# The loads of the late modulation tiles on GpSimd's queue instead of SyncE's

## The chip, the cores and the metric

The kernel runs on 8 cores of one Trainium2 chip, the same program on every core with its own data and without traffic between the cores. The metric is the device time in microseconds of the slowest core. A core has TensorE (PE), VectorE (DVE), ScalarE (ACT), GpSimd (POOL) and SyncE (SP, which here only issues transfers and waits), an SBUF and 16 DMA engines, which all queues of the core share.

## The reference

One layer of a transformer block with two mixers side by side: a differential attention and a gated linear recurrence in both directions. 512 tokens and 256 context tokens of width 2048, 8 heads of each mixer, float32. Cut to what matters here:

```python
m = (silu(cond) @ w_ada + b).reshape(6, 2048)    # sh1, sc1, gt1, sh2, sc2, gt2
p = modulate(h, sh1, sc1) @ w_in                 # attention q k v; recurrence q zf zb i g
mixed = concat(da_output(diff_attend(...)), hg_output(scan forward + scan backward))
h = layer_norm(ALPHA * h + gt1 * (mixed @ w_out))
u = modulate(h, sh2, sc2)
out = layer_norm(ALPHA * h + gt2 * (relu(u @ w_ff1) ** 2 @ w_ff2))
```

The first two of the six modulation vectors (shift and scale of the input) are needed before anything else. The other four, 2 x 2048 x 2048 weights for each pair, are needed only from the first layer norm on. They are the **late tiles**.

## The kernel before

Every core computes 64 of the 512 tokens, and for them the keys, values and recurrent states over all tokens. Weights come as **chunks** of 128 x 1024 float32 (512 KB). ACT copies a chunk into a rounded high part (`split_hi`, L1011), DVE subtracts to get the low part (`split_lo`, L1316), and PE multiplies high and low parts in three passes. In the stages up to the values a chunk lands in one of two buffers `raw` (L51), the split parts in a ring of three slots `w2` (L54).

The stages, in order of time in the profiled execution:

- Start, to about 163 us: the early modulation (`adar`), the modulated input (`xst`, loaded by ACT's queue, modulated by POOL, split by ACT and DVE), first chunks.
- Heads, to about 640 us. `ORDER` (`_order`, L72) lists the chunks: six **stripes** per head (two each of the recurrence's gate ZF, its gate ZB and the attention's keys K, over all tokens) and, between them, the six **own** chunks of the next head (over the core's own tokens). Each stripe has two slots e, in which ACT and DVE do the gate chains, rope, softmax and scans of the present and the last head (`slot`, L1148 and L1590).
- Values, 32 steps to about 841 us: `gathered` (L866) multiplies the attention maps (16 steps), then the recurrence's maps (16 steps), with the input, `valued` (L885) the result with the value weights. In the second half SP also loads the first chunks of the output projection ahead, into the buffers `rawb`, as the slabs of the input come free.
- Output projection, layer norm, the two feed-forward products, second layer norm.

The late tiles are 128 pieces of 128 x 1024 (512 KB each, `wada_late`), in two buffers `adab`. DVE multiplies a tile with `silrow` and sums it along the row in one instruction (`ada_sum`, L1637, the instruction L1644), which raises `ada_summed`. Where the sums stand in DVE's program is written out by hand: `ada_turns` gives the slots (6 turns in the first head, 11 in heads 1 to 6, 8 in the last), `ada_own` four more behind own chunks (in heads 1 to 6, so 15 turns each), `ADA_STEPS` (L116) one or two in each of the last 16 steps of the values, 24 in all. SP loads tiles 0 and 1 behind the first chunks, as soon as `silrow_full` tells that the buffers' earlier content is used; then its program follows the same order: for every sum it waits until the sum is done and loads the tile after next into the same buffer.

```python
def ada_next():
    t = next(turns)
    if t + 2 < ADA_TURNS:
        sp.wait_ge(S["ada_summed"], t + 1)
        ada_load(t + 2)
```

Between these, SP loads the chunks: chunk m + 2 when chunk m is split (`lo_ready`, L529 is the load). DVE's order inside a chunk is the split of a later chunk first, then the slot and the sums. All of SP's loads go through one queue (q1), those of ACT through q10, those of POOL through q0, of the kind software_dynamic.

POOL does little: it modulates x (L651), loads the tables cs, before and the masks (L656 to L658), clears a few buffers (the last are qz, L663), adds up levels of the recurrence in the values (L668 to L680), loads xo (L683) when all late tiles are summed, and does three operations of the first layer norm.

ACT's gate chain of ZB (`gate_chain(h - 1, 1)`, L1191) stands behind the last own chunk of a head in the kernel before; the diff doesn't touch it.

## Time and profile before

| What | Before |
|---|---|
| Device time, median of 3 runs | 1323.44 us |
| Runs | 1317.60, 1323.44, 1334.89 us |
| The profiled execution's own time | 1317.43 us |
| Span of its slowest core, core 7 | 1315.6 us (the eight: 1301.3 to 1315.6) |
| PE, DVE, ACT, POOL busy | 84%, 78%, 51%, 6% of the span |
| HBM | 337.27 MB read, 257 GB/s over the span |
| Chain that ended last | DVE 29%, DMA 29%, PE 25%, issue 6%, ACT 5%, DVEq 4% |
| of it, landings of late tiles (`adab<-wada_late`) | 7% |
| DVE's idle ahead of the sums (L1644) | 45.2 us, 44.8 of it until a late tile landed |
| DMA queues, share of 16 engines | q1 (SP) 78.7%, q10 (ACT) 1.6%, q0 (POOL) 0.3% |

The profiled execution is one run; its own time is 0.5% below the median of the runs. The times of the rows are counted from the span's start on core 7. A busy PE of 84% over the whole span hides that the stages have different limits, so the rows below are taken by stretch.

### The profile page before, as it was taken

The numbers are of one execution on the slowest core, as the hardware profiler recorded it, in microseconds if no ns is written. First come the engines' busy times: TensorE is split into PE (matmuls) and PEld (weight loads), VectorE is DVE, ScalarE is ACT, GpSimd is POOL, SyncE is SP. The second block draws the span as 40 slices with busy tenths as digits, with TensorE's granted clock in tenths as the row PEclk, the third lists the DMA queues.
The fourth block names the chain that finished last, engine by engine and source line by source line (L and its number), as shares of the span: only waits on it lengthen the run. The fifth ranks groups of instructions, "written<-read, shape, count | busy, mean of one in ns | idle before, by whom it ended". The sixth has DMA issues, their size and how long they took to land.

```text
span 1315.6 us, 14982 instructions; the slowest of 8 cores (1301.3 to 1315.6 us)
## 1 busy us (share of the span) xinstructions
PE 1104.4 (84%) x5262; PEld 844.8 (64%) x5262; DVE 1029.1 (78%) x1393; ACT 673.3 (51%) x840; POOL 73.1 (6%) x70
## 2 busy tenths in 40 slices
PE   3777889999999999999788988774798987787674
PEld 1222578888888888877677866652655665555553
DVE  4787658787888888776898775598899998787775
ACT  3776534434353443524444422373787876676671
POOL 0233400000000000000050000001000000000000
PEclk8988989999999999999899999797999989898896
DMA  9899755888788787855545789987899999999990
GB/s 276 288 339 334 226 156 172 263 240 256 238 233 253 249 258 250 255 166 173 148 144 130 211 267 320 309 267 255 265 336 333 328 334 339 329 329 337 334 336 27
DMA packets 91753, 338.82 MB, mean 258 GB/s; under 512 B 10512, under 2 KB 10976, under 8 KB 87584
## 3 DMA queue, kind: packets, MB, share of 16 engines
q1 hardware_dynamic: 88560, 329.64, 78.7%
q10 hardware_dynamic: 2720, 6.85, 1.6%
q0 software_dynamic: 400, 1.38, 0.3%
q8 instruction: 43, 0.70, 0.2%
q14 instruction: 30, 0.25, 0.1%
HBM read 337.27 MB, written 0.56 MB: 257 GB/s over the span
## 4 chain that ended last, share of the span: by engine, by line
DVE 29%; DMA 29%; PE 25%; issue 6%; ACT 5%; DVEq 4%; SPq 1%; POOL 0%; ACTq 0%; POOLq 0%
DVE w L1320 15%; PE acc L743 14%; DMA rawb<-wstream 12%; DMA adab<-wada_late 7%; ACT w L1020 4%; DMA raw<-wstream 3%; DVE adab L1644 3%; PE sc L882 3%; DMA xst<-xc 3%; DMA lamv<-small 2%; PE acc L942 1%; DMA raw<-wown 1%; PE qb L761 1%; PE tb L800 1%; DVEq L1575 1%
## 5 line engine op out<-in xcount | busy, mean ns | idle before, releaser
L743 PE MATMUL acc<-x,w 128*128 128x512 f32 (+1 forms) x1920 | 371.4, 352 | 13.4 <-DVE w L1320 8.6
L1320 DVE TENSOR_TENSOR w<-rawb,w 128x1024 fp32r<-128x1024 f32 x266 | 312.8, 1220 | 52.7 <-ACT w L1020 51.3
L743 PEld LDWEIGHTS acc<-x,w 128*128 128x128 f32 x1920 | 308.3, 190 | 63.6 <-issue 13.4
L1020 ACT ACTIVATE w<-rawb 128x1024 fp32r<-128x1024 f32 x266 | 269.4, 1052 | 53.7 <-DMA rawb<-wstream 41.9
L1020 ACT ACTIVATE w<-raw 128x1024 fp32r<-128x1024 f32 (+1 forms) x146 | 152.7, 1051 | 221.3 <-DMA raw<-wown 77.7
L1320 DVE TENSOR_TENSOR w<-raw,w 128x1024 fp32r<-128x1024 f32 (+1 forms) x146 | 176.2, 1215 | 66.7 <-ACT w L1020 66.4
L1644 DVE CUSTOM_DVE_ANT_0 adab<-adab,silrow 128x1024 f32<-128x1024 f32 x128 | 155.9, 1218 | 45.2 <-DMA adab<-wada_late 44.8
L942 PE MATMUL acc<-w,fhl 128*128 128x512 f32 x512 | 146.5, 434 | 27.0 <-DVE w L1320 23.6
L987 PE MATMUL sc<-w,uhl 128*128 128x512 f32 x512 | 143.7, 423 | 24.9 <-DVE uhl L1817 9.9
L942 PEld LDWEIGHTS acc<-w,fhl 128*128 128x128 f32 x512 | 100.5, 207 | 66.3 <-ACT w L1020 27.4
L987 PEld LDWEIGHTS sc<-w,uhl 128*128 128x128 f32 x512 | 96.3, 201 | 71.6 <-issue 30.6
L831 PE MATMUL sc<-w,silc 128*4 128x512 f32 x256 | 82.0, 463 | 47.9 <-DVE w L1402 46.5
L1402 DVE TENSOR_TENSOR w<-adar,w 128x1024 fp32r<-128x1024 f32 x64 | 79.0, 1255 | 30.2 <-ACT w L1049 29.5
L831 PEld LDWEIGHTS sc<-w,silc 128*4 128x4 f32 x256 | 21.1, 93 | 102.8 <-issue 62.8
L1049 ACT ACTIVATE w<-adar 128x1024 fp32r<-128x1024 f32 x64 | 65.3, 1051 | 39.8 <-DMA adar<-wada_early 18.3
L882 PE MATMUL sc<-dah,xk 128*128 128x512 f32 x168 | 47.5, 439 | 9.6 <-ACT xk L1146 7.5
L761 PE MATMUL qb<-w,x 128*128 128x384 f32 (+1 forms) x312 | 54.8, 318 | 0.8 <-ACT w L1020 0.8
L897 PE MATMUL acc<-w,w 128*128 128x256 f32 x256 | 39.6, 300 | 16.9 <-DVE w L1587 16.9
L761 PEld LDWEIGHTS qb<-w,x 128*128 128x128 f32 x312 | 49.7, 190 | 4.1 <-issue 1.1
L897 PEld LDWEIGHTS acc<-w,w 128*128 128x128 f32 x256 | 35.2, 199 | 22.2 <-issue 20.4
L942 PE MATMUL acc<-w,mix 128*128 128x512 f32 x128 | 39.2, 450 | 11.8 <-DVE w L1320 11.7
L882 PEld LDWEIGHTS sc<-dah,xk 128*128 128x128 f32 x168 | 35.4, 217 | 17.7 <-issue 10.2
(238 smaller groups left out, 1065.4 us busy)
## 6 DMA issues: line engine op xcount, KB each, us to landing
rawb<-wstream SPq DMA_DIRECT2D x266, 512.0 KB, 18.4
adab<-wada_late SPq DMA_DIRECT2D x128, 512.0 KB, 5.1
raw<-wstream SPq DMA_DIRECT2D x101, 512.0 KB, 5.7
adar<-wada_early SPq DMA_DIRECT2D x32, 1024.0 KB, 9.4
raw<-wown SPq DMA_DIRECT2D x41, 512.0 KB, 4.9
xst<-xc ACTq DMA_DIRECT2D x16, 384.0 KB, 9.5
xkf<-xt SPq DMA_DIRECT2D x14, 384.0 KB, 5.0
mrow<-rows SPq DMA_DIRECT2D x16, 256.0 KB, 4.5
```

Of the source, the lines that this page charges most:

```text
L743: ins = pe.matmul(bank[:, lo:hi], w2[slot_of(n)][:, w, kk * P:(kk + 1) * P], x2[:, CK * j + kk, lo // OWN:hi // OWN, x, :], start=j == 0 a ...
L761: ins = pe.matmul(qb[:, P * (b0 - 3 * t):P * (b1 - 3 * t)], x2[:, t, A0 // OWN, :, :], w2[slot_of(n)][:, w, P * (b0 - first):P * (b1 - fir ...
L831: ins = pe.matmul(sc[0:4, g % 2 * 512:(g % 2 + 1) * 512], silc4[:, 2 * j + kk, :], w2[ada_ring_at(n) % RING_A][:, w, kk * 512:(kk + 1) * 512],
L882: ins = pe.matmul(bank, slab(i)[:, x, t * P:(t + 1) * P], maps[a][:, t, :], start=p == 0 and t == 0, stop=p == 2 and t == NT_TILES - 1)
L897: ins = pe.matmul(acc_all[:, 2 * HV * h:2 * HV * (h + 1)], y2[m % 2][:, h, :, :], w2[slot_of(n)][:, :, HV * h:HV * (h + 1)], start=i == 0 ...
L942: ins = pe.matmul(acc_all[:, col:col + 512], act, w2[slot_of(n)][:, w, b * 512:(b + 1) * 512], start=first and w == 0, stop=last and w == ...
L987: ins = pe.matmul(sc[:, 0:512], uhl[:, 2 * i + kk, :, :], w2[slot_of(n)][:, w, kk * 512:(kk + 1) * 512], start=i == 0 and kk == 0 and w == ...
L1020: act.activation(whi(slot)[:, 0:width(n)], buf[:, 0:width(n)], ACT.Copy).then_inc(S["hi_ready"], 1)
L1049: act.activation(whi(ada_ring_at(n) % RING_A), adar[t % 4][:, 2 * half:2 * half + 2, :].rearrange("p k n -> p (k n)"), ACT.Copy).then_inc( ...
L1320: tt(wlo(slot)[:, 0:w], raw_of(n)[0][:, 0:w], w2[slot].bitcast(f32)[:, 0, 0:w], ALU.subtract).then_inc(S["lo_ready"], 1)
L1402: tt(wlo(ada_ring_at(n) % RING_A), adar[t % 4][:, 2 * half:2 * half + 2, :].rearrange("p k n -> p (k n)"), w2[ada_ring_at(n) % RING_A].bit ...
L1644: dve.tensor_tensor_reduce(adab[b][:, :], adab[b][:, :], silrow[:, b * 1024:(b + 1) * 1024], 1.0, 0.0, ALU.mult, ALU.add, madd[:, t:t + 1] ...
```

## The change

The loads of the late tiles leave SP's program and go into POOL's. There every load of tile t, from 2 on, waits for the sum of tile t - 2, as before, and nothing else is waited for. Tiles 0 to 105 stand behind POOL's last clearing of qz (the wait for `silrow_full` is gone; POOL has waited for the input by then), tiles 106 to 127 behind its last level sum, ahead of the load of xo. The 24 in the bounds is the number of turns in the values, and the 2 the number of buffers. The sums stay where they are in DVE's program, and SP's loads of chunks keep their order and waits.

```diff
--- before.py
+++ after.py
@@ -547,35 +547,11 @@
                     sp.wait_ge(S["lo_ready"], n - IN_PLACE - RAW_A + 1)
                 load(n)
 
-            turns = iter(range(ADA_TURNS))
-
-            def ada_load(t):
-
-                sp.dma_start(adab[t % 2][:, :], wada_late[t]).then_inc(S[f"ada_loaded{t % 2}"], 16)
-
-            def ada_next():
-
-                t = next(turns)
-                if t + 2 < ADA_TURNS:
-                    sp.wait_ge(S["ada_summed"], t + 1)
-                    ada_load(t + 2)
-
-            sp.wait_ge(S["silrow_full"], 1)
-            for t in range(2):
-                ada_load(t)
             for n in range(STARTED, A_CHUNKS):
                 for m in splits(n):
                     if EARLY + IN_PLACE + RAW_A <= m + RAW_A < A_CHUNKS:
                         sp.wait_ge(S["lo_ready"], m + 1)
                         load(m + RAW_A)
-                kind, h, c = ORDER[n]
-                if kind == "own":
-                    if ada_own(h, c):
-                        ada_next()
-                    continue
-                for e in slots_of(h, c):
-                    for _ in range(ada_turns(h, e)):
-                        ada_next()
 
             def values_load(i):
 
@@ -624,8 +600,6 @@
             for m in range(KT):
                 if m + 2 < KT:
                     values_load(KT + m + 2)
-                for _ in range(ADA_STEPS[KT + m]):
-                    ada_next()
                 for i in range(IN_SLABS + IN_LATE):
                     if rawb_after(i) == m + 1:
                         sp.wait_ge(S["y_full"], KT + m + 1)
@@ -662,6 +636,15 @@
             pool.memset(qz[0][:, :], 0.0)
             pool.memset(qz[1][:, :], 0.0).then_inc(S["zero_ready"], 1)
 
+            def ada_load(t):
+
+                if t > 1:
+                    pool.wait_ge(S["ada_summed"], t - 1)
+                pool.dma_start(adab[t % 2][:, :], wada_late[t]).then_inc(S[f"ada_loaded{t % 2}"], 16)
+
+            for t in range(ADA_TURNS - sum(ADA_STEPS.values()) + 2):
+                ada_load(t)
+
 
             pool.wait_ge(S["t_full"], t_inter(HEADS - 1) + 1)
             for d in range(2):
@@ -679,6 +662,8 @@
                     qh = halves(lfo[d][:, :], l, q)
                     pool.tensor_tensor(qh, qh, total(lfo[d][:, :], l, 1 - q, d).to_broadcast([P, nb, m]), ALU.add).then_inc(S["lev_sum"], 1)
 
+            for t in range(ADA_TURNS - sum(ADA_STEPS.values()) + 2, ADA_TURNS):
+                ada_load(t)
             pool.wait_ge(S["ada_summed"], ADA_TURNS)
             pool.dma_start(xo[:, :, :], xown).then_inc(S["xo_loaded"], 16)
```

## Rows read from the trace of the kernel before

**Rows 1.** Busy us by stretch: PE, PEld, DVE, ACT, POOL; then clock, DMA share, GB/s

```profile
163.00:210.00 47.00, 39.75 (x208) 34.41 (x208) 25.70 (x41) 21.41 (x32) 0.35 (x2) 0.93 0.54 163
210.00:595.00 385.00, 376.33 (x2142) 327.93 (x2142) 316.46 (x558) 153.40 (x233) 0.00 (x0) 1.00 0.78 237
740.00:841.00 101.00, 85.32 (x424) 70.69 (x422) 64.29 (x84) 28.59 (x37) 0.00 (x0) 0.95 0.91 295
367.80:376.60 8.80, 8.39 (x51) 7.33 (x49) 8.26 (x18) 2.80 (x4) 0.00 (x0) 1.00 0.84 244
```

**Rows 2.** Waits from 163 to 640 us: total, times, longest

```profile
PE acc L743 <- DVE w L1320: 8.6, 8, 2.0
```

**Rows 3.** PE in order of time at a last stripe

```profile
378.03 1.18 PE L743 MATMUL acc<-x,w 128*128 128x512 f32 x5 [1.84 <-DVE w L1320]
```

**Rows 4.** DVE in order of time, a head: start, us, instruction, [idle before]

```profile
160.28 2.69 DVE L1320 TENSOR_TENSOR w<-adar,w 128x768 fp32r<-128x768 f32 x3
...
351.55 1.22 DVE L1644 CUSTOM_DVE_ANT_0 adab<-adab,silrow 128x1024 f32<-128x1024 f32 x1
...
358.82 1.23 DVE L1644 CUSTOM_DVE_ANT_0 adab<-adab,silrow 128x1024 f32<-128x1024 f32 x1 [0.84 <-DMA adab<-wada_late]
...
366.61 1.22 DVE L1644 CUSTOM_DVE_ANT_0 adab<-adab,silrow 128x1024 f32<-128x1024 f32 x1 [1.28 <-DMA adab<-wada_late]
```

**Rows 5.** Late tiles, 163 to 640 us: sums, issues (ns), us to landing

```profile
L1644 DVE CUSTOM_DVE_ANT_0 adab<-adab,silrow x104: 1197/1218/1228, 180.9 to 594.0; 128x1024 f32<-128x1024 f32 x104
L554 SPq DMA_DIRECT2D adab<-wada_late x104: 327/328/328, 182.1 to 595.3; - x104
...
DMA to landing us min/median/max: 3.5/4.9/6.8
```

**Rows 6.** Chain of waits, 752 to 842 us: shares by line; first link

```profile
by line: DMA adab<-wada_late 59.8%; DVE adab L1644 17.1%; DVE w L1320 6.4%; DVE gate L1685 3.7%; DVE ors L1676 3.7%; DVE w L1587 2.7%; DVE ybuf L1691 1.3%; DVEq L1684 1.3%; ACT w L1020 1.2%; DVE hv L1678 0.8%; issue 0.8%; DVE gate L1687 0.8
...
755.54 7.41 DMA adab<-wada_late
```

**Rows 7.** Late tiles, 640 to 860 us: sums (ns), us to landing

```profile
L1644 DVE CUSTOM_DVE_ANT_0 adab<-adab,silrow x24: 1211/1224/1227, 735.2 to 840.2; 128x1024 f32<-128x1024 f32 x24
...
DMA to landing us min/median/max: 4.5/6.6/10.5
```

**Rows 8.** SP's queue in order of time: start, us, issue

```profile
147.84 0.90 SPq L554 DMA_DIRECT2D adab<-wada_late  x2
...
345.83 0.33 SPq L554 DMA_DIRECT2D adab<-wada_late  x1
...
352.81 0.33 SPq L554 DMA_DIRECT2D adab<-wada_late  x1
```

**Rows 9.** POOL in order of time

```profile
61.34 3.35 POOL L651 TENSOR_SCALAR xst<-xst,modc 128x256 f32<-128x256 f32 x1
...
157.19 0.56 POOL L651 TENSOR_SCALAR xst<-xst,modc 128x256 f32<-128x256 f32 x1 [3.72 <-DMA xst<-xc]
...
160.67 0.73 POOL L656 DMA_DIRECT2D cs<-const  x1 [2.17 <-DVE x L1397]
...
163.18 0.20 POOL L663 MEMSET qz<- 128x128 f32 x1
...
689.75 0.65 POOL L680 TENSOR_TENSOR lfo<-lfo 128x256 f32<-128x256 f32 x1
841.78 0.55 POOL L683 DMA_DIRECT2D xo<-xown  x1 [151.38 <-DVE madd L1644]
```

**Rows 10.** DMA issues of the span: times, KB each, median us to landing

```profile
xst<-xc ACTq DMA_DIRECT2D x16, 384.0 KB, 9.5
...
cs<-const POOLq DMA_DIRECT2D x1, 512.0 KB, 4.2
xo<-xown POOLq DMA_DIRECT2D x1, 512.0 KB, 8.4
```

**Rows 11.** DMA issues from 345.8 to 346.1 us

```profile
adab<-wada_late SPq DMA_DIRECT2D x1, 512.0 KB, 5.4
```

## The prediction

> **What bounds the kernel now.** I read the busy time by stretch first, because one share over the whole span mixes stages with different limits. From 210 to 595 us, where the heads are projected and most of the late tiles are summed, PE is busy 376.33 of 385 us at a granted clock of 1.00, the upper of its two levels; DVE is busy 316.46 us and the DMA share is 0.78 [rows 1]. So the heads are PE's, with 8.7 us of idle in them, and that idle is the most a better supply could give back there. The list of waits then says who makes that idle: PE waited for a DVE split 8.6 us in 8 places [rows 2]. In the heads this is the last stripe: in the one that I follow below PE starts it at 378.03 after 1.84 us of idle, released by DVE's split [rows 3]. DVE is a servant with 18% of slack, but it works in program order, and at this one place of a head it is late already.
>
> The late tiles are summed by DVE from two buffers. A load of tile t+2 is issued when tile t is summed, so load and sum form a loop: sum (1.22 us [rows 4]), issue, landing, sum. In the heads the landing takes 3.5 us at best, 4.9 in the median, 6.8 at most [rows 5]. From 740 to 841 us, beside the value projections, the picture is another one: PE 85.32 of 101 us, DVE 64.29, DMA share 0.91 [rows 1]. Of the 90 us of the chain of waits from 752 to 842 us 59.8%, 54 us, are landings of late tiles [rows 6], in seven links of 7.7 us in the mean (the first is 7.41). Over all loads of that stretch the median is 6.6, the ends 4.5 and 10.5 [rows 7]. There the loop itself is the limit.
>
> So the change touches a loop that is nearly tight in the heads and the limit in the values. The question is what it adds to one turn of the loop, from the end of a sum to the landing of the tile after next. I call that delta.
>
> **The change part by part.**
>
> *Taken from SP:* 126 waits and 128 issues of 0.33 us [rows 8]. SP waits for DVE in the order in which DVE works: the split of a chunk, then the sums, then the next split. A wait for a sum thus never holds a chunk load back behind something that comes later on DVE, and taking it away frees no load in the heads. I cost it at nothing there; what hides it is DVE's own order, and without that cover it would be worth at most the 0.33 us of an issue per turn. In the values SP also loads weights ahead (rawb) whenever PE has finished a gathered product. Those loads stood behind the second sum of a step and now go ahead of its late tile. That makes a deeper SP queue, not a shorter chain.
>
> *The first two tiles* are issued at 147.84 now [rows 8], in the middle of the start, and would come behind POOL's last qz memset at 163.18 [rows 9]. The first sum starts at 180.9 [rows 5], 17 us later, so they aren't missed. Their 1 MB leaves the way of the loads of x: POOL waited 3.72 us for one until 157.19 [rows 9]. PE had a stripe to work on then, so I take -0.5 us, between nothing and -3.7.
>
> *The last 22 tiles* stand behind POOL's level sums. The last of those starts at 689.75 [rows 9], and the first of these tiles can't be asked for before the sum that starts at 735.2 [rows 7]: no cost, with 45 us of cover. POOL's level sums in turn come behind 106 loads, the last of which is asked for at 595.3 now [rows 5], well ahead of them. The load of xo keeps its wait.
>
> *Added on POOL:* dispatch and generation. SP issues 0.04 us after the sum: 351.55 plus 1.22 is 352.77, the issue stands at 352.81 [rows 4, 8]. The only POOL load that waits for such a sum is xo: the last sum starts at 840.2 and takes 1.22 [rows 7], so it ends at 841.4; the issue stands at 841.78 [rows 9], some 0.35 us later, so +0.3. The landing in a quiet moment: 4.2 us for cs, of the same 512 KB, against 3.5 for SP's quickest [rows 10, 5], +0.7. Together delta would be 1.0 where nothing else moves; I take 0.9, since the quickest of 104 is set against a single load.
>
> The Trainium skill (DMA: Bandwidth & Descriptors, SWDGE vs HWDGE vs iDMA, and its table of latencies) says the same of the direction: descriptors for a GpSimd load are written in software, first byte about 1 us against 0.6. By that figure alone, my estimate from this page, delta would be 0.4 plus the dispatch, 0.7, and the heads below would cost 8 us in place of 11; the trace's own quiet pair says more, and it decides.
>
> *The other loads in flight* change delta too, and here the trace of before shows no direct case. Now a late tile stands in line behind a chunk that was issued before it and ahead of one issued after it. In a second queue it shares with both. The nearest rows: x on ACT's queue beside a deep SP queue took 9.5 us for 384 KB, xo on POOL's 8.4 us beside the rawb stream [rows 10]. In the heads one chunk or none is in flight as a rule, so this can take 0.6 us off (no more standing behind a chunk) or add 0.7 (a chunk issued just after shares instead of standing behind): half of the spread between the best landing and the median, to either side. Ends for delta in the heads: 0.3 and 1.6. I stay at 0.9, nearest to the quiet row, because the DMA engines have 22% of idle there.
>
> *What delta costs in a head.* I follow the one from 345 to 378 us. The load for the sum at 351.55 was issued at 345.83 and landed in 5.4 us, 0.3 us before it was needed [rows 8, 11, 4]. With delta 0.9 this sum is 0.6 late. The sum at 358.82 waited for its tile already (0.84 us), and that tile is asked for by the sum before: 1.5 late. The sum at 366.61 waited too (1.28 us): 2.4 late [rows 4]. From there to the split of the last stripe DVE is busy 8.26 of 8.8 us [rows 1], which gives 0.5 back. The split, and with it PE, is 1.9 us late: 3 delta - 0.8. PE has no idle to make it good. Six heads have this many turns (15 each); I take them alike: 6 x 1.9 = **+11 us**. Delta 0.3 gives 0.1 per head, 1 us; 1.6 gives 4.0 per head, 24 us.
>
> *The values.* Seven links of 7.7 us. The nearest row is xo, 8.4 us, issued at the end of this very stretch; with the dispatch a link becomes 8.7: **+7 us**. Upper end: 9.5 as x had, +0.3: 7 x 2.1 = +15. Lower end: the shortest landing of the stretch, 4.5, would take 20 off, but PE has only 15.7 us of idle there and the DMA engines 9: **-9**.
>
> Sum: 11 + 7 - 0.5 = +17.5. The profiled execution took 1317.4 us, so 1335. The median of the three runs, 1323.4, lies 6 us above it; against that the forecast is **1341 us**, 1.3% slower. A measurement of this kernel tells some 2% from no change, so this would count as the same.
>
> **The rivals.**
>
> *As quick as before, or a little better (0.20).* A late tile no longer stands behind chunks, so that the median landing stays 4.9 in spite of the slower start; delta 0.3 by dispatch alone. Heads +1, values about -5, start -0.5: 1319 us, between 1310 and 1328. For it: landings of up to 10.5 us in the values, where 3.5 has been seen [rows 5, 7]. Against it: xo, with a queue of its own, still took 8.4 us [rows 10].
>
> *Slower by over 2%: the loop becomes the bound of the heads (0.22).* Place: the two-buffer loop from 210 to 595 us. Price: heads and values together 25 delta - 5, which passes 26 us, 2%, at delta 1.3. With delta 1.6 it is 24 us and 7 x 1.6 = 11: +35, 1358 us. For it: 104 issues from 182.1 to 595.3 us [rows 5], 4.0 us each, leave two buffers 7.9 us for a turn of the loop, and it takes 1.2 + 4.9 and the issue now; and the turns are not spread evenly. Against it: the DMA share of 0.78.
>
> *Descriptor writing waits for DVE (0.08).* POOL is held up by something in this trace: a 128x256 operation took 3.35 us at 61.34 [rows 9]. Should the writing of descriptors be held so by DVE, half of those 3.35 us less a normal 0.5 on each load makes delta 2.3: 6 x 6.1 + 7 x 2.4 = +54, 1377 us. Against it: the issue of cs took 0.73 us from 160.67, while DVE ran three two-input splits from 160.28 to 162.97 [rows 9, 4].
> The Trainium skill (SBUF — State Buffer, the box on the "DVE blocks DMA" trap) has this rule for DVE's two-port modes, with a load of 620 ns that takes 3100; under Who interferes with whom it adds that two-input operations were not seen to do it. DVE's splits and sums here have two inputs, and the row of cs agrees with that addition.
>
> *Faster by over 2% (0.04).* It needs 26 us. All of PE's idle in the heads (8.7), the 9 of the values and the 3.7 of the start make 21. Only something that no row shows could do it.
>
> **How the numbers follow.** Forecast 0.46, for itself between 1328 and 1350; as quick 0.20; loop-bound 0.22; held by DVE 0.08; much faster 0.04. Within 2% are the first two, 0.66; slower 0.22 + 0.08 = 0.30; faster 0.04. The range from 1313 to 1364 leaves out the last two cases and the outer parts of the second and third.
>
> **What would show it.** In the trace after: issues of late tiles on POOL of about 0.55 us, 0.3 us behind the sum; landings in the heads of 5.2 to 6 us in the median in place of 4.9; PE's idle ahead of the last stripe of a head near 3.7 us in place of 1.84; the stretch of the heads some 11 us longer; seven longer links in the values. A median landing at or under 4.9, or PE's idle unchanged, makes the step on delta wrong. A shorter stretch of the values makes the step on the second queue wrong: then it was the standing in line that cost, and my nearest row, xo, was no measure for it. POOL issues far above 0.55 us would speak for the lock.

## The result, and the profile after

The changed kernel takes **1346.6 us** in the median of four runs (1345.1 to 1358.9) beside 1325.1 us for the kernel before (a fourth run has joined the three of the table ahead of the prediction): 1.0184 times as long, with an interval of 1.0140 to 1.0229. The forecast was 1341 us, 1.3% slower, in a range of 1313 to 1364. The same pair, measured again later, gave 1.0110 (1.0075 to 1.0145). The forecast lies between the two, and their intervals just meet, at 1.014. Both exclude "no change"; whether the first pair is over 2% slower its interval doesn't tell. Slow executions, most of them with the cores of a die at a lower granted clock, are left out of every ratio.

The page of the changed kernel, profiled at 1347.2 us on core 7: busy time of each engine, two of its queues, the lines of the chain that ended last (shares of the span), and the sums of late tiles (busy us, mean ns | idle ahead of them, what ended it).

```profile
PE 1133.1 (84%) x5262; PEld 867.5 (64%) x5262; DVE 1029.5 (77%) x1393; ACT 674.4 (50%) x840; POOL 137.3 (10%) x198
...
q1 hardware_dynamic: 70128, 262.52, 59.5%
q0 software_dynamic: 18832, 68.49, 16.8%
...
DVE w L1305 15%; PE acc L728 11%; DMA adab<-wada_late 11%; DMA rawb<-wstream 10%; DVE adab L1629 5%; ACT w L1005 3%; DMA raw<-wstream 3%; PE acc L927 3%; DMA xst<-xc 2%; DMA raw<-wown 2%; PE sc L867 2%; DVE g L1489 1%; DMA adar<-wada_early 
...
L1629 DVE CUSTOM_DVE_ANT_0 adab<-adab,silrow 128x1024 f32<-128x1024 f32 x128 | 156.0, 1219 | 66.3 <-DMA adab<-wada_late 66.0
```

Lines have moved by 15: the sums are L1629 now, DVE's split L1305, PE's projection L728. POOL's queue carries 68 MB, 67 of which were SP's. DVE does the same work, 156 us of sums, but waits for late tiles 66.0 us in place of 44.8, and their landings are 11% of the chain in place of 7%. So the loop did get slower. How far that reached the end is read by stretch, on core 7 (that of [rows 1]) and on core 4, where nothing else happened.

Core 7 after, from 210 to 595 and from 212 to 310 us: busy us of PE, PEld, DVE, ACT, POOL; then granted clock, DMA share, GB/s.

```profile
210.00:595.00 385.00, 371.53 (x2021) 324.21 (x2020) 296.21 (x516) 150.70 (x228) 48.56 (x92) 0.94 0.72 227
212.00:310.00 98.00, 97.81 (x483) 86.14 (x482) 73.57 (x132) 34.40 (x53) 11.62 (x22) 0.81 0.67 210
```

The same on core 4, after and then before (the longer stretch alone):

```profile
210.00:595.00 385.00, 372.78 (x2109) 324.55 (x2108) 310.12 (x547) 152.38 (x232) 51.78 (x98) 0.99 0.73 235
212.00:310.00 98.00, 94.72 (x529) 82.19 (x529) 78.75 (x140) 37.91 (x59) 13.21 (x25) 0.98 0.77 235
```

```profile
210.00:595.00 385.00, 379.27 (x2159) 330.54 (x2158) 316.49 (x556) 156.01 (x237) 0.00 (x0) 1.00 0.73 239
```

On core 4 PE is busy for 6.5 us less, at a clock of 0.99 in place of 1.00, and did 2109 instructions in the 385 us instead of 2159, 2.3% less. The DMA share stayed at 0.73, so the DMA engines were no busier. On core 7 there is a second thing in the heads: a clock of 0.94 in place of 1.00 [rows 1], from a stretch of 98 us at 0.81, in which it did 483 instructions where core 4 did 529 in the same 98 us. Core 6 had the stretch too, no core of the profile before did. The spans show whom it hit:

```profile
core 4: 1327.5 us, clock 0.923
...
core 6: 1339.6 us, clock 0.900
core 7: 1345.4 us, clock 0.901
```

The same stretch turned up later on two cores of a kernel that leaves every load on SP's queue (third_values_sp, below), so I don't count it as the change's doing.

The late tiles in the heads on core 4: sums (ns, first and last start), issues, DVE's wait, us to landing; after and then before.

```profile
L643 POOL DMA_DIRECT2D adab<-wada_late x106: 527/528/536, 163.3 to 604.5; - x106
L1629 DVE CUSTOM_DVE_ANT_0 adab<-adab,silrow x104: 1196/1219/1228, 180.7 to 602.9; 128x1024 f32<-128x1024 f32 x104
...
  DMA adab<-wada_late: 30.8, 22
...
DMA to landing us min/median/max: 3.7/4.8/8.2
```

```profile
L1644 DVE CUSTOM_DVE_ANT_0 adab<-adab,silrow x104: 1199/1218/1228, 184.4 to 595.1; 128x1024 f32<-128x1024 f32 x104
L554 SPq DMA_DIRECT2D adab<-wada_late x104: 327/328/431, 185.6 to 596.3; - x104
...
  DMA adab<-wada_late: 12.7, 16
...
DMA to landing us min/median/max: 3.4/4.8/6.3
```

An issue takes 528 ns instead of 328. The time between the starts of the first and the last sum is the length of the heads, 410.7 us before (184.4 to 595.1) and 422.2 after: 11.5 us more. One figure like that from every core makes a table that can be compared between kernels. It gives medians over the 8 cores, in us, from the starts of sums 0, 103, 104 and 127 ("to the end" is from sum 127 on). "Landing" is the mean for the heads and for the values, "waits" DVE's idle ahead of the sums in each, "PE idle" that of the heads. The names from before_again on are those of the experiments.

| Kernel | Heads | Values | To the end | Landing | Waits | PE idle |
|---|---|---|---|---|---|---|
| before | 411.7 | 102.4 | 473.7 | 4.7, 6.4 | 14, 27 | 13.3 |
| before_again | 413.4 | 101.6 | 475.3 | 4.8, 6.3 | 16, 27 | 14.5 |
| after | 425.2 | 108.2 | 477.8 | 5.1, 7.2 | 31, 38 | 20.8 |
| after_again | 418.9 | 107.9 | 476.1 | 5.0, 7.1 | 28, 38 | 17.6 |
| heads_pool | 417.3 | 101.2 | 474.7 | 5.0, 6.3 | 26, 26 | 18.3 |
| values_pool | 412.1 | 106.5 | 473.8 | 4.8, 7.0 | 15, 36 | 13.4 |
| sp_relay | 415.4 | 103.6 | 473.2 | 4.7, 6.3 | 19, 29 | 15.2 |
| pool_small | 414.7 | 103.3 | 473.1 | 4.9, 6.3 | 15, 26 | 14.5 |
| third_heads_pool | 415.0 | 107.4 | 476.3 | 5.4, 7.1 | 10, 37 | 15.7 |
| third_values_pool | 423.0 | 98.4 | 476.8 | 5.1, 8.4 | 30, 10 | 20.7 |
| third_both_pool | 416.0 | 98.7 | 474.9 | 5.4, 8.5 | 12, 9 | 15.1 |
| third_values_sp | 414.4 | 97.5 | 476.2 | 4.8, 7.9 | 16, 4 | 13.2 |
| third_both_sp | 412.7 | 97.3 | 475.0 | 5.1, 7.8 | 5, 4 | 13.0 |

The start is left out: the first sum stands between 180.1 and 182.8 us in all of them. Every stretch that has its late tiles on POOL's queue in two buffers is longer than before, by 4 to 14 us; the others by some 4 at most. Each row is one profiled execution, and heads of the same program differ in them by up to 8 us (heads_pool and after), so a difference of 2 or 3 us between two rows settles nothing. The rows come from four sets of runs; of the three sets of experiments, on three chips, only the last has a profile of the kernel before, before_again.

What DVE and POOL do around one issue, core 7 after, in order of time:

```profile
357.12 1.22 DVE L1629 CUSTOM_DVE_ANT_0 adab<-adab,silrow 128x1024 f32<-128x1024 f32 x1
```

```profile
358.64 0.53 POOL L643 DMA_DIRECT2D adab<-wada_late  x1 [3.91 <-DVE madd L1629]
```

The sum ends at 357.12 + 1.22 = 358.34, POOL issues at 358.64: 0.30 us behind, where SP took 0.04.

In the values, the chain of waits on core 7 from 765 to 866 us, that is [rows 6] after the change: the shares by line, and every landing in it (start, us).

```profile
by line: DMA adab<-wada_late 59.6%; DVE adab L1629 16.4%; DVE w L1305 6.9%; DVE gate L1670 3.3%; DVE ors L1661 3.3%; issue 3.2%; DVE w L1572 3.0%; DVE ybuf L1676 1.1%; DVEq L1669 1.1%; ACT w L1005 1.0%; DVE hv L1663 0.7%; DVE gate L1672 0.7
...
767.77 7.55 DMA adab<-wada_late
...
782.10 8.50 DMA adab<-wada_late
...
792.15 5.39 DMA adab<-wada_late
...
813.65 7.55 DMA adab<-wada_late
...
825.64 8.51 DMA adab<-wada_late
...
838.69 8.96 DMA adab<-wada_late
...
852.07 8.63 DMA adab<-wada_late
...
862.26 5.13 DMA adab<-wada_late
```

Before there were seven such landings, 7.7 us in the mean. Now there are eight, 7.5 us in the mean, each with some 0.3 us of dispatch ahead of it. Over all cores the chain of this stretch has 7.1 landings of 7.2 us before, and 8.1 of 7.8 us after.

### The profile page after: what moved, and what is told of

Read it like the earlier page. It is cut to its first block, busy times and chain, and to the rows that moved or that the text cites. A ratio compares the mean times of both kernels' runs of the same rounds, so it can differ in the third digit from the quotient of the medians.

```text
span 1345.4 us, 14982 instructions; the slowest of 8 cores (1322.2 to 1345.4 us)
## 1 busy us (share of the span) xinstructions
PE 1133.1 (84%) x5262; PEld 867.5 (64%) x5262; DVE 1029.5 (77%) x1393; ACT 674.4 (50%) x840; POOL 137.3 (10%) x198
## 4 chain that ended last, share of the span: by engine, by line
DVE 32%; DMA 29%; PE 20%; issue 9%; ACT 5%; DVEq 4%; SPq 0%; POOL 0%; ACTq 0%; POOLq 0%
DVE w L1305 15%; PE acc L728 11%; DMA adab<-wada_late 11%; DMA rawb<-wstream 10%; DVE adab L1629 5%; ACT w L1005 3%; DMA raw<-wstream 3%; PE acc L927 3%; DMA xst<-xc 2%; DMA raw<-wown 2%; PE sc L867 2%; DVE g L1489 1%; DMA adar<-wada_early 1%; DVEq L1560 1%; DVE xkf L1559 1%
## 5 line engine op out<-in xcount | busy, mean ns | idle before, releaser
L728 PE MATMUL acc<-x,w 128*128 128x512 f32 (+1 forms) x1920 | 387.7, 363 | 16.4 <-DVE w L1305 13.4
L728 PEld LDWEIGHTS acc<-x,w 128*128 128x128 f32 x1920 | 323.6, 199 | 67.5 <-issue 13.1
L1305 DVE TENSOR_TENSOR w<-rawb,w 128x1024 fp32r<-128x1024 f32 x266 | 312.8, 1220 | 54.9 <-ACT w L1005 54.3
L1305 DVE TENSOR_TENSOR w<-raw,w 128x1024 fp32r<-128x1024 f32 (+1 forms) x146 | 176.0, 1213 | 78.9 <-ACT w L1005 78.3
L1629 DVE CUSTOM_DVE_ANT_0 adab<-adab,silrow 128x1024 f32<-128x1024 f32 x128 | 156.0, 1219 | 66.3 <-DMA adab<-wada_late 66.0
L927 PE MATMUL acc<-w,fhl 128*128 128x512 f32 x512 | 149.4, 441 | 23.1 <-DVE w L1305 21.0
L972 PE MATMUL sc<-w,uhl 128*128 128x512 f32 x512 | 146.5, 429 | 25.3 <-DVE uhl L1802 10.3
L972 PEld LDWEIGHTS sc<-w,uhl 128*128 128x128 f32 x512 | 97.5, 203 | 73.2 <-issue 31.8
L643 POOL DMA_DIRECT2D adab<-wada_late x128 | 67.8, 530 | 536.2 <-DVE madd L1629 536.2
L746 PE MATMUL qb<-w,x 128*128 128x384 f32 (+1 forms) x312 | 57.9, 331 | 1.9 <-ACT qc L1095 1.4
L746 PEld LDWEIGHTS qb<-w,x 128*128 128x128 f32 x312 | 52.4, 202 | 6.1 <-issue 3.6
L882 PE MATMUL acc<-w,w 128*128 128x256 f32 x256 | 39.4, 298 | 14.5 <-DVE w L1572 14.5
L1206 ACT ACTIVATE w<-sc 128x512 fp32r<-128x512 f32 x32 | 19.1, 596 | 58.3 <-PE sc L867 58.2
```

What stands on the lines that cost most here:

```text
L643: pool.dma_start(adab[t % 2][:, :], wada_late[t]).then_inc(S[f"ada_loaded{t % 2}"], 16)
L728: ins = pe.matmul(bank[:, lo:hi], w2[slot_of(n)][:, w, kk * P:(kk + 1) * P], x2[:, CK * j + kk, lo // OWN:hi // OWN, x, :], start=j == 0 a ...
L746: ins = pe.matmul(qb[:, P * (b0 - 3 * t):P * (b1 - 3 * t)], x2[:, t, A0 // OWN, :, :], w2[slot_of(n)][:, w, P * (b0 - first):P * (b1 - fir ...
L882: ins = pe.matmul(acc_all[:, 2 * HV * h:2 * HV * (h + 1)], y2[m % 2][:, h, :, :], w2[slot_of(n)][:, :, HV * h:HV * (h + 1)], start=i == 0 ...
L927: ins = pe.matmul(acc_all[:, col:col + 512], act, w2[slot_of(n)][:, w, b * 512:(b + 1) * 512], start=first and w == 0, stop=last and w == ...
L972: ins = pe.matmul(sc[:, 0:512], uhl[:, 2 * i + kk, :, :], w2[slot_of(n)][:, w, kk * 512:(kk + 1) * 512], start=i == 0 and kk == 0 and w == ...
```

## The experiments

My theory: **the loop**. Sum, issue, landing, sum runs in two buffers with next to no slack, and every part of a microsecond added to a turn reaches DVE, and through DVE's next split PE. The rivals: the second queue itself slows other loads (the chunks); the writing of descriptors on POOL disturbs DVE or is disturbed; and in the values the transport is the limit, however many buffers there are.

Each ratio is against the kernel before in the same set of runs. It compares the slowest core, and which core that is changes from run to run. So here is a second figure from the same runs: the span of the middle core (median of the eight, mean over the same executions) less that of the kernel before in the same set, in us, with a 95% interval of 1.5 to 3 us to either side.

| Kernel | Middle core |
|---|---|
| after_again | +12.5 |
| heads_pool | +8.1 |
| values_pool | +6.6 |
| sp_relay | +4.6 |
| pool_small | +16.0 |
| third_heads_pool | +10.2 |
| third_values_pool | +5.0 |
| third_values_sp | -5.5 |
| third_both_sp | -6.7 |
| third_both_pool | +1.2 |

**One part alone: heads_pool and values_pool.** Only tiles 0 to 105 on POOL's queue, or only the last 22. In the second kernel, for instance, SP keeps its loop up to tile 105, and POOL's later loads have semaphores of their own:

```diff
-            for t in range(ADA_TURNS - sum(ADA_STEPS.values()) + 2):
-                ada_load(t)
...
             for t in range(ADA_TURNS - sum(ADA_STEPS.values()) + 2, ADA_TURNS):
-                ada_load(t)
+                pool.wait_ge(S["ada_summed"], t - 1)
+                pool.dma_start(adab[t % 2][:, :], wada_late[t]).then_inc(S[f"ada_later{t % 2}"], 16)
```

heads_pool:

> Tiles 0 to 105 are loaded from POOL's queue, the last 22 from SP's as before the change. Loop theory (the longer way from a sum to the landing of the tile after next costs, each stage by itself): from the first sum to the sum of turn 103 about 13 us longer than before on the middle core, from turn 104 to the last sum unchanged within 2 us; ratio near 1.010. Rival, second queue (the two queues share and so all loads come later): the same in the heads. Rival, both stages hang together (a late start of the values costs there): values 3 us or more longer although their loads are as before.

values_pool:

> Only the last 22 tiles are loaded from POOL's queue. Loop theory: heads unchanged within 2 us, from turn 104 to the last sum about 7 us longer; ratio near 1.005. With the run of the heads alone the two sum up to the whole change, +20 us within 5. Rival, rest of the change (something else, such as SP's freed program or the order of the weights loaded ahead, makes the loss): values under 3 us longer.

Measured: heads_pool 1.0050 (1.0013 to 1.0087), values_pool 1.0054 (1.0026 to 1.0082). The stages are independent: heads_pool adds 5.6 us to the heads and nothing to the values, values_pool 4.1 us to the values and nothing to the heads. Each is less than I had expected (13 and 7 us, 20 in all within 5), for I had taken these from the first profile of the changed kernel; in the middle core they are 8.1 and 6.6. The second queue as such predicted the same for the heads, so this pair doesn't tell it from the loop. The two ratios together, 1.0104, are close to what the whole change gave when it was measured again:

> The changed kernel once more, to stand on the same chip as the kernels that are set against it. If the two stages add up (heads alone and values alone gave 1.005 and 1.0054), the ratio is near 1.011. If the change has a cost that neither half has, it stays near the 1.018 of the first comparison.

after_again: 1.0110 (1.0075 to 1.0145). So two losses of about 0.5% each add up (in the middle core 14.7 us of the two beside 12.5), and no third part is needed. The first pair's further 0.7% is about as much as the two intervals allow.

**Delay alone: sp_later, which failed, and sp_relay.** The loads stay on SP's queue and only come later. First with two 64-byte transfers from HBM to HBM ahead of each:

```diff
                     sp.wait_ge(S["ada_summed"], t + 1)
+                    for k in range(2):
+                        sp.dma_start(spare[2 * t + k:2 * t + k + 1, :], const[0:1, 0:16]).then_inc(S["spare_done"], 16)
                     ada_load(t + 2)
```

> The kernel before, late tiles on SP's queue, but SP issues two transfers of 64 bytes between the wait for a sum and the load of the late tile, so that every load goes out about 0.7 us later (2 x 0.33). No second queue, no work on POOL. Loop theory: the delay alone does it, heads 8 to 12 us longer, values about 5 us longer, ratio near 1.010; median landing in the heads not over 5.0 us. Rival, second queue: the loads stand in one line as before, heads and values together under 4 us longer. Rival, the delay also holds up SP's chunk loads: chunks land later and the heads lose more than after the change.

Measured: 1.605 (1.593 to 1.617). It's no test of a small delay. Its DMA issues (KB each, median us to landing):

```profile
adab<-wada_late SPq DMA_DIRECT2D x128, 512.0 KB, 17.8
raw<-wstream SPq DMA_DIRECT2D x101, 512.0 KB, 18.1
...
spare<-const SPq DMA_DIRECT2D x252, 0.1 KB, 14.4
```

The small transfers themselves took 14.4 us to land, and whatever stood behind them in the queue came as late: chunks 18.1 us in place of some 6. That is the third of the outcomes named above, chunk loads held up, and it says nothing on the other two. It looks like a queue in order behind slow entries; whether it is that order or the DMA engines' own time wasn't tested.

So the delay went ahead of the issue. POOL waits for the sum and tells SP after three small clearings:

```diff
-                    sp.wait_ge(S["ada_summed"], t + 1)
+                    sp.wait_ge(S["relayed"], t + 1)
                     ada_load(t + 2)
...
+            def relay(t):
+                pool.wait_ge(S["ada_summed"], t + 1)
+                pool.drain()
+                for k in range(3):
+                    ins = pool.memset(spare[:, 20 * k:20 * k + 20], 0.0)
+                ins.then_inc(S["relayed"], 1)
```

> The kernel before, late tiles on SP's queue, but SP waits for POOL, which waits for the sum and then makes three small memsets: each load of a late tile goes out about 0.65 us later than before, without a second queue. Loop theory: this does what the change does, heads 4 to 10 us and values 4 to 7 us longer, ratio 1.007 to 1.012, landings as before (median 4.9 in the heads). Rival, second queue: the loads stay in one line, so heads and values together under 4 us longer.

One turn of it on core 4, DVE's sum and SP's issue:

```profile
363.06 1.23 DVE L1659 CUSTOM_DVE_ANT_0 adab<-adab,silrow 128x1024 f32<-128x1024 f32 x1 [1.01 <-DMA adab<-wada_late]
```

```profile
364.67 0.33 SPq L556 DMA_DIRECT2D adab<-wada_late  x1
```

The sum ends at 364.29, the issue stands at 364.67: the delay came out at 0.38 us, 0.34 more than before and not the 0.65 meant. It costs 1.0076 (1.0041 to 1.0112); in the table heads +2 to +4, values +1 to +2 against the two profiles of before. Landings are as before, 4.7 and 6.3 us. The ratio lies in the range of the loop theory, but the stages don't reach its 4 to 10 and 4 to 7 us, with half the delay that was meant, and at 3 to 6 us together they lie at the mark of the rival, under 4. In the middle core it costs 4.6 us (2 to 7), beside 12.5 for the changed kernel in the same set. A third of a microsecond per turn without a second queue and without descriptors on POOL thus gives a loss clear of noise, about a third of the whole on the middle core; by the ratios it is two thirds. The rest isn't explained by this run. (A chunk's load that stands behind the delayed one in SP's program is held back as well, so some of it may be that.)

**Descriptors alone: pool_small.** The kernel before, and POOL loads 64 bytes per partition into a spare tile behind every sum, so that POOL issues as often as in the changed kernel, and nobody needs the data:

```diff
+            def small_load(t):
+                pool.wait_ge(S["ada_summed"], t + 1)
+                if t > 0:
+                    pool.wait_ge(S["spare_done"], 16 * t)
+                pool.dma_start(spare[:, :], wada_late[t][:, 0:16]).then_inc(S["spare_done"], 16)
```

> The kernel before, late tiles on SP's queue, and POOL generates a load of 128 rows of 64 bytes behind nearly every sum, 8 KB in 128 pieces like the rows of a late tile. Loop theory: nothing waits for these, time unchanged within 4 us. Rival, descriptor writing on POOL disturbs DVE or the DMA engines: DVE's sums or splits longer than 1.22 us, or landings of late tiles 0.3 us or more above 4.9, and 5 us or more in the heads.

Measured: 1.0123 (1.0086 to 1.0160), but not where the rival needs it. Heads and values are within 1 to 3 us of before, waits for late tiles too. The loss stands between them, where the clearing of `gks`, the first thing behind these loads in POOL's program, starts 19 us late on core 4:

```profile
L680 POOL MEMSET gks<- x2: 543/543/543, 668.1 to 668.5; 128x512 f32 x2
```

```profile
L668 POOL MEMSET gks<- x2: 527/528/529, 649.4 to 649.9; 128x512 f32 x2
```

POOL had waited 436 us for landings of its own small loads, fell behind the sums, and so began its level sums late: an artefact of my wait, and a hint what any slow thing costs on POOL ahead of them. The issues took 534 to 557 ns on this core throughout, and cost the heads nothing that can be seen. It is a weak test by itself, for such a load makes 32 packets and a late tile 144 (4064 and 18432 more on POOL's queue than before, for 127 and 128 loads). But in the changed kernel too an issue never took over 536 ns in the heads of core 4, and DVE's sums kept their 1219 ns (1218 before). Nor did late tiles land later in pool_small (4.9 and 6.3 us). No held issue and no longer sum is seen, so that rival falls; whether the writing of 144 packets' descriptors delays other transfers isn't tested by it.

**A third buffer.** If the loop is the cause, a third buffer must take the loss away with the loads still on POOL's queue. Two free places were found: one while heads 0 to 4 are worked on (its rows are 1 KB pieces), one in the values.

```diff
-                if t > 1:
-                    pool.wait_ge(S["ada_summed"], t - 1)
-                pool.dma_start(adab[t % 2][:, :], wada_late[t]).then_inc(S[f"ada_loaded{t % 2}"], 16)
+                ada_fetch(pool, t)
...
+    def ada_fetch(eng, t):
+        b, need, _ = ADA_PLAN[t]
+        if need > 0:
+            eng.wait_ge(S["ada_summed"], need)
...
+        eng.dma_start(ada_place(t), ada_source(t)).then_inc(S[f"ada_loaded{b}"], 16)
```

`ADA_PLAN` gives tile t the buffer that is free first, and the count of sums that frees it. First one buffer at a time, on POOL's queue:

> The changed kernel with a third buffer for the late tiles in heads 0 to 4 (in columns of the map tiles that are not yet written, in rows of 1 KB). A sum then has the time of two other sums to get its tile. Loop theory: DVE hardly waits for late tiles in these heads, the heads come back to within 5 us of before, values stay 5 to 7 us longer, ratio near 1.008 or less, and 5 us or more better than the changed kernel in the heads. Rival, second queue or descriptor writing: more loads in flight change nothing, heads as after the change or worse.

> The changed kernel with a third buffer for the last 22 tiles, in the place of the row buffers of the slabs, which are free by then. Loop theory: the seven links in which DVE waits for a late tile go, values 8 us or more shorter than after the change, so at or under those of before (103 us); heads as after the change. Rival, the DMA engines are the limit of the values (share 0.9): values within 3 us of the changed kernel.

Measured: third_heads_pool 1.0087 (1.0053 to 1.0121), third_values_pool 1.0043 (1.0005 to 1.0081), against 1.0110 without. The three intervals overlap; in the middle core third_values_pool gains 7.5 us on after_again and third_heads_pool 2.2, each to within 3, so by the runs alone only the first is clear. In the values it is plain: 98.4 us, 9.5 less than after_again and 3 to 4 less than before. Late tiles land *later*, 8.4 us in the mean, and it no longer matters. In the heads the kernel holds its own comparison. Means over the cores, against before_again (of another chip): heads 1 to 4, which have the third buffer, are 0.1 us longer each and DVE waits 0.3 us for late tiles in each at most; heads 5 and 6, which have two, are 1.5 us longer each, and DVE waits 5.7 and 3.9 us. In after_again, with two buffers everywhere, heads 1 to 4 are 0.5 us longer each and 5 and 6 again 1.8. So in the profiles the loop carries most of what heads 1 to 4 lose. The heads gained 4.0 us on after_again, a little less than the 5 expected, and what is left in heads 1 to 4 is below what one profile settles.

**Both buffers, on either queue, with a profile of before from the same chip.** The last set asks whether POOL's queue still costs anything once the loop is loose, and whether the kernel before was itself held by the loop.

> The kernel before, profiled beside the three others on one chip, so that the stages of the last kernels have a before of their own chip. If the chip of the second set was not itself slower in the heads, the medians over the cores are again near 412 us for the heads and 102 us for the values, late tiles landing in 4.8 and 6.4 us in the mean. If they come out near 415 us or more, part of the +3.3 us of the relay kernel and of the +3.6 us left with a third buffer in the heads is the chip and not the delay.

> The kernel before with a third buffer for the late tiles of the values, loads still on SP's queue. Loop theory: in the values the two-buffer loop is the limit, DVE waits 27 us there for late tiles, and a third buffer takes most of that away as it did on POOL's queue (38 to 10 us): values 97 us or less in place of 102, the heads as before, ratio 0.996 (0.993 to 0.999). Rival, the transport is the limit there (DMA share 0.91): a third load in flight only lands later, values 101 to 103 us, ratio 1.000. Rival, the two queues: if POOL's own queue is what made the third buffer work, SP's puts the third load behind the weights loaded ahead, and values stay at 102 us.

> As the last, and with a third buffer for heads 0 to 4 as well, loads on SP's queue. Loop theory: DVE's 14 us of waits for late tiles in the heads fall to about 5 us, of PE's 13.8 us of idle there some 2 to 3 us go; with the values 7 to 8 us less in all, ratio 0.994 (0.991 to 0.998). Rival, the heads are PE's and the loop only just fits: heads 411 to 413 us, no more than the values' gain, ratio 0.996 as the kernel with the third buffer in the values alone.

> The changed kernel with both third buffers. Loop theory: with the loop loosened the slower issue and landing of POOL's loads cost nothing where there are three buffers: heads +1 in heads 1 to 4 and +2.6 in heads 5 and 6 that have two buffers, in all about 415 us; values 98 us; after the values +2 us as in the changed kernel; ratio 1.001 (0.998 to 1.004), some 1% under the changed kernel. Rival, the second queue itself is what costs (it delays the chunks): heads stay at 419 us, ratio 1.004 or more, and it lies 6 us above the same kernel on SP's queue by the queue alone even where DVE waits for no late tile.

Measured: before_again has heads of 413.4 us and values of 101.6, nearer to the 412 and 102 of the first profile than to the 415 that I had named as the sign of a difference between chips; the chip of the set before has no profile of before itself, so this stays a guess for it. third_values_sp **0.9964** (0.9933 to 0.9995), third_both_sp **0.9945** (0.9919 to 0.9970), third_both_pool 1.0011 (0.9979 to 1.0044). All three ratios are those of the loop theory (0.996, 0.994, 1.001). But one sign of the rival to the last of them came true as well, as told below: third_both_pool lies more than 6 us above the same kernel on SP's queue. The rival that the transport limits the values falls: 97.5 and 97.3 us in place of 101.6. What limits them then is shown by the chain of third_both_sp from 740 to 840 us, shares by line:

```profile
by line: DMA raw<-wstream 31.5%; PE sc L918 17.5%; DMA adab<-wada_late 7.2%; DVE w L1356 7.1%; DVE adab L1683 5.8%; PE tb L946 4.7%; PE acc L933 3.9%; DVE ors L1715 3.4%; DVE gate L1724 3.4%; ACT w L1056 3.2%; PE acc L978 2.0%; DVE w L1623 
```

Late tiles are 7% of it, in place of 60% [rows 6]; the landings of the value weights, `raw`, have taken over, which have two buffers as well. In the heads the last kernel gained less than I expected, 0.7 us for 2 to 3: DVE's waits fell from 16 to 5 us, but PE's idle only from 14.5 to 13.0. With heads of 412.7 us the rival named for this kernel is right there: the heads are PE's, and before the change the loop just fitted.

third_both_sp beats both kernels, by 0.55% the one before. Between it and third_both_pool lie 0.66%, with intervals that don't meet, though in the profile only 3 to 4 us: 3.3 in the heads, of which 2 in heads 5 and 6 with their two buffers, and 1.4 in the values. In the middle core it is 8.0 us (5 to 11). Beside the 12.5 us that POOL's queue costs with two buffers (after_again, in its own set) this isn't small: the third buffers take about a third of its price away, and the rest stays. Some of that is still the loop, in heads 5 and 6, but for most of it the theory has no account. The chunks' landings point to the rival: `raw<-wstream` in the heads 5.66 us in the mean there, 5.35 in third_both_sp, and ACT waits 42 us for them there in place of 29. That this is the cause wasn't tested alone.

Last, core 2 of third_values_sp shows the stretch of lower clock that core 7 of the changed kernel had, with all loads on SP's queue, from 200 to 305 us:

```profile
200.00:305.00 105.00, 103.64 (x513) 91.43 (x512) 80.45 (x143) 40.98 (x62) 0.00 (x0) 0.81 0.69 210
```

## Why the prediction was right, step by step

*Dispatch.* Predicted +0.3 us; measured 0.30 against 0.04, +0.26. An issue of 0.53 us, as predicted 0.55.

*Quiet landing.* Predicted +0.7, cut to delta 0.9 in all. Measured on core 7 the mean landing in the heads went from 4.86 to 5.39 us, over the cores from 4.8 to 5.2, and to 5.0 in after_again. Delta was 0.8 on core 7, but 0.5 to 0.7 over the cores. The one load of cs was too dear a row: POOL's quickest late tile of the heads took 3.7 us, 0.2 more than SP's [rows 5]. The median of core 7 is 5.0, below the 5.2 to 6 that I had named as the sign, so by that sign the step was too large; the mean rose further because the slowest loads did, from 6.8 [rows 5] to 9.4 us. On core 4 the median stayed at 4.8 us, and only the longest went from 6.3 to 8.2. A median at or under 4.9 was to make the step on delta wrong: by that it was, on half of the cores of after and on all of after_again (4.7 to 4.9). It was wrong in size, not in direction, for each core's dispatch is 0.26 us longer and the mean landings grew.

```profile
DMA to landing us min/median/max: 3.7/5.0/9.4
```

*The heads.* Predicted 1.9 us per head, +11. Measured +13 in after (medians of the table), +5.5 in after_again against before_again. The same program of the heads gave 417, 419, 423 and 425 us in four profiles, the kernels with SP's queue 412 to 414; the forecast lies inside. The mechanism was only half as I told it. I put all of it into PE's idle ahead of the last stripe. PE's wait for DVE's split over the heads, total, times, longest, on core 4 after:

```profile
PE acc L728 <- DVE w L1305: 9.7, 7, 2.8
```

Before it was 4.7 us in 7 places there, so +5.0 for six heads, 0.8 each. On core 7 the same wait rose from 8.6 [rows 2] to 13.4 us. PE's idle in all grew by 7.5 us in the medians of the table; of the rest most stands in the clock, 0.99 for 1.00 on core 4 and 0.94 on core 7, a term that my sum didn't have. The sign of 3.7 us of idle in place of 1.84 was met in one head of core 7 at most (the longest is 3.8); in the head that the prediction follows it was 1.47.

Apart from the stretch at 0.81 the clock's term isn't independent of PE's idle. Behind PE's longest wait of the heads on core 4 after, for DVE's split, the granted clock fell to 0.50, the lower of its two levels:

```profile
263.48 4.81 PE L728 MATMUL acc<-x,w 128*128 128x512 f32 x17 [2.80 <-DVE w L1305]
```

```profile
263.60:267.00 3.40, 3.40 (x11) 2.92 (x12) 3.15 (x4) 3.22 (x4) 0.53 (x1) 0.50 0.69 224
```

Over the eight cores the clock fell 17 times in the heads after, 14 of them at one of PE's long waits, and 5 times before (the fall at the start of the heads, on every core, left out). I add up for each core what the clock took, the length of each stretch below 1.00 times what was missing. The medians of PE's idle and of that are 13.3 + 3.4 us before, 14.5 + 2.6 in before_again, 17.6 + 5.1 in after_again and 20.8 + 7.7 in after. Without both, 393 to 397 us of the heads are left on every core that had no stretch at 0.81, in all thirteen profiles. So a wait of PE costs its own length and often a fall of the clock behind it.

With delta at 0.5 to 0.7, my own 3 delta - 0.8 gives 0.7 to 1.3 us per head: the step from delta to PE's idle was of the right size, delta a little too large, and the clock made up for it. That the figure for the heads fits so well is in part luck, two errors of opposite sign. By the estimate from the lower figure of the Trainium skill (DMA: Bandwidth & Descriptors, Latency and other measured facts), delta 0.7, the heads would have cost 8 us; the four profiles lie on both sides of it, and heads_pool costs 8.1 in the middle core.

*The values.* Predicted seven links of 8.7 in place of 7.7, +7. Measured +5.8 (after), +6.3 (after_again), +4.1 (values_pool). The sum was right, its picture only in part: on the chain of core 7 the links stay at 7.5 us plus dispatch, and one more turn of the loop waits, eight in place of seven. Over all cores both happened, 8.1 links of 7.8 us in place of 7.1 of 7.2, and the longer link is 0.6 us plus 0.3 of dispatch, near the 1.0 predicted. The mean over all landings rose from 6.4 to 7.2, so turns that had just fitted no longer did. My nearest row, xo at 8.4 us, was a fair upper mark.

*The start*, predicted -0.5 us: nothing to be seen. *SP's 126 waits and issues*, costed at nothing: no stretch shows a gain.

*The rivals.* As quick as before: no, delta stayed above 0.3. Loop the bound of the heads, +35 us: no, heads and values together came to +19 and +12. Descriptor writing held by DVE: no, issues took 527 to 536 ns in the heads of core 4, none longer, beside DVE's two-input splits and sums. The addition in the Trainium skill (SBUF — State Buffer, under Who interferes with whom) that two-input operations weren't seen to hold POOL up agrees with it.

*What stays open.* Why the same heads on POOL's queue took 417 us in one profile and 425 in another. PE's idle (18.3 and 20.8 us) and what the clock took (3.4 and 7.7) account for most of it; mean landings of 5.0 and 5.1 to 5.2 us go along with that, and what makes them differ wasn't found. The prediction priced what the second queue does to the late tiles and not what it does to the chunks; of the 8.0 us that POOL's queue still costs with three buffers some may lie there, and where the rest lies isn't shown. And the stretch behind the last sum, 473.7 in before and 477.8 in after, where nothing was changed: before_again has 475.3 and third_both_pool 474.9, so I don't count it.

## What to carry to other kernels

Before a load is moved to another queue, look at who asks for it: where a consumer frees the buffer and the load starts only then, the time from that signal to the landing is paid once per turn, and a move that made it 0.5 to 0.8 us longer cost 1.1 to 1.8% here, not all of it by way of the loop. A loop of that kind shows in the profile as landings on the chain while the DMA engines still have idle time. One more buffer helped on either queue (97 us in place of 102 in the values on SP's): third buffers were worth 6.7 us of the middle core's span on SP's queue and 11.3 on POOL's, the choice of the queue 12.5 with two buffers and 8.0 with three. With it the next limit, here the landings of the value weights in their own two buffers, can be read off the chain.

## What the runs showed of the hardware

- 64-byte transfers from HBM to HBM on SP's queue landed in 14.4 us in the median, and 512 KB loads behind them in the same queue in 18 us instead of 5 to 6 (sp_later).
- Two cores, 6 and 7 in the changed kernel and 2 and 3 in third_values_sp, had a granted clock of 0.81 for 100 us and more early in the heads, between the two levels, while the others had 0.98 to 1.00 in the same time. PE was busy for nearly all of it, and the heads of these cores took some 10 us longer than those of the others. The Trainium skill (TensorE: Matmul & The Clock Gate, Part 1) has a state of 13 sixteenths, which is 0.8125, for a whole die; here the other two cores of the die didn't have it.
- A 512 KB load was issued 0.30 us after the instruction that released it on POOL and 0.04 us after on SP, and the issue itself took 0.53 and 0.33 us.
- Behind a wait of PE of 2.80 us in the heads (core 4 after) the granted clock fell to 0.50 for 3.4 us.
- In third_values_pool and third_values_sp a third load in flight made each landing longer (8.4 and 7.9 us instead of 7.1 and 6.3) and the stretch shorter.
